# Norm of the next super-tile emitted inside the FFN's second down-projection, in 256-column steps

### Which function is being tuned?

```python
def rmsnorm(x, g):
    xf = x.astype(jnp.float32)
    y = xf * lax.rsqrt(jnp.mean(xf * xf, axis=-1, keepdims=True) + EPS)
    return (y * g.astype(jnp.float32)).astype(x.dtype)

def modulated_norm(x, g, mod, k):
    return rmsnorm(x, g) * (1 + scale) + shift      # shift, scale from mod[:, 3k], mod[:, 3k+1]

def swiglu(x, w_gu, w_down):
    g, u = jnp.split(x @ w_gu, 2, axis=-1)
    return (jax.nn.silu(g) * u) @ w_down

def ffn_sublayer(h, g, mod, k, w_gu, w_down):
    return h + FFN_RES * gate_of(mod, k) * swiglu(modulated_norm(h, g, mod, k), w_gu, w_down)
```

### What does the change do?

The norm of a super-tile becomes a list of steps of 256 columns, with buffers of its own (`nhb`). The steps of super-tile 0 run before its weights are loaded; those of super-tile 1 are emitted during the down-projection of super-tile 0's second half, after the odd output chunks, up to three in each tile (two in the last call). The load goes from SyncE's queue to ScalarE's, the square from ScalarE to GpSimd, the sum's banks from 4 and 5 to 0 and 1. The halves become 11 and 11 blocks, so that each ends with a group of one block.

```diff
--- before.py
+++ after.py
@@ -461,6 +461,33 @@
             if barrier:
                 S.barrier()
 
+    def norm_steps(self, l, k, tiles, offs, hn, hn_b, bufs):
+        S = self.S
+        nhb, sq, rs = bufs
+        steps = []
+        cnt = [0]
+        for ti, (off, n, j) in enumerate(tiles):
+            for sub in range(n // 256):
+                def step(ti=ti, off=off, j=j, sub=sub):
+                    i = cnt[0]
+                    cnt[0] += 1
+                    b = nhb[i % 2]
+                    r = rs[i % 2]
+                    m = 256
+                    a0 = off + sub * 256
+                    S.dma("act", b[:, :, :], self.hsv(self.hs, a0, m), writes=[b], sembuf=b)
+                    S.op("pool", lambda e: e.tensor_tensor(out=sq[:, :, :], in0=b[:, :, :], in1=b[:, :, :], op=ALU.mult), reads=[b], writes=[sq])
+                    ss = self.PB[i % 2]
+                    S.mm([lambda e, c=c: e.matmul(ss[:, :m], self.ones_b[:], sq[:, c, :], start=(c == 0), stop=(c == NCH - 1)) for c in range(NCH)], reads=[sq, self.ones_b], writes=[ss])
+                    S.op("act", lambda e: e.activation(out=r[:, :], in_=ss[:, :m], func=AF.Sqrt, scale=1.0 / D, bias=self.eps_t[:]), reads=[ss, self.eps_t], writes=[r])
+                    S.op("dve", lambda e: e.reciprocal(out=r[:, :], in_=r[:, :]), reads=[r], writes=[r])
+                    S.op("dve", lambda e: e.tensor_tensor(out=b[:, :, :], in0=b[:, :, :], in1=r[:, :].unsqueeze(1).to_broadcast([128, NCH, m]), op=ALU.mult), reads=[b, r], writes=[b])
+                    o = offs[ti] + sub * 256
+                    for c in range(NCH):
+                        S.op("act", lambda e, c=c: e.activation(out=hn[:, c, o:o + m], in_=b[:, c, :], func=AF.Identity, scale=self.GS[:, l, k, c, j:j + 1], bias=self.mod_ap(l, 3 * k, c, j)), reads=[b, self.GS, self.modT], writes=[hn_b[ti]], skip_self=(c > 0 or sub > 0))
+                steps.append(step)
+        return steps
+
     def down(self, l, act, nk, wdram, gate_m, coef, tiles, offs, act_b=None):
         S = self.S
         with ExitStack() as esl:
@@ -497,14 +524,15 @@
             cur.append(t)
             tot += t[1]
         supers.append(cur)
-        HALVES = [(0, 12), (12, 10)]
-        NA = 12
+        HALVES = [(0, 11), (11, 11)]
+        NA = 11
         with ExitStack() as esf:
             act = S.sb("act", [128, NA, self.STMAX], BF16, esf)
             hn = S.sb("hn", [128, NCH, self.STMAX], BF16, esf)
             hbs = [S.sb(f"hb{i}", [128, NCH, 512], F32, esf) for i in range(2)]
-            sq = S.sb("sq", [128, NCH, 512], BF16, esf)
-            rs = [S.sb(f"rs{i}", [128, 512], F32, esf) for i in range(2)]
+            nhb = [S.sb(f"nhb{i}", [128, NCH, 256], F32, esf) for i in range(2)]
+            sq = S.sb("sq", [128, NCH, 256], BF16, esf)
+            rs = [S.sb(f"rs{i}", [128, 256], F32, esf) for i in range(2)]
             wg = [S.sb(f"wg{i}", [128, NCH, 256], BF16, esf) for i in range(2)]
             wu = [S.sb(f"wu{i}", [128, NCH, 256], BF16, esf) for i in range(2)]
             sg = [S.sb(f"sg{i}", [128, 512], BF16, esf) for i in range(2)]
@@ -518,24 +546,33 @@
             cnt = 0
             grp = 0
             hcnt = 0
-            for st in supers:
-                offs = []
-                o = 0
+
+            def offs_of(st):
+                offs, o = [], 0
                 for t in st:
                     offs.append(o)
                     o += t[1]
-                self.norm_pass(l, k, st, offs, hn, hn_b, bufs=(hbs, sq, rs), barrier=False)
-                for (j0, nj) in HALVES:
+                return offs
+
+            pending = self.norm_steps(l, k, supers[0], offs_of(supers[0]), hn, hn_b, (nhb, sq, rs))
+            for si, st in enumerate(supers):
+                offs = offs_of(st)
+                for f in pending:
+                    f()
+                pending = []
+                nxt = self.norm_steps(l, k, supers[si + 1], offs_of(supers[si + 1]), hn, hn_b, (nhb, sq, rs)) if si + 1 < len(supers) else []
+                for hi, (j0, nj) in enumerate(HALVES):
                     for gi, g0 in enumerate(range(0, nj, 2)):
+                        nb = min(2, nj - g0)
                         s_ = grp % 2
                         grp += 1
                         c0 = (j0 + g0) * 128
-                        S.dma("pool", wg[s_][:], wgu[:, c0:c0 + 256].rearrange("(c p) n -> p c n", p=128), writes=[wg[s_]], sembuf=wg[s_])
-                        S.dma("pool", wu[s_][:], wgu[:, DFF + c0:DFF + c0 + 256].rearrange("(c p) n -> p c n", p=128), writes=[wu[s_]], sembuf=wu[s_])
+                        S.dma("pool", wg[s_][:, :, :nb * 128], wgu[:, c0:c0 + nb * 128].rearrange("(c p) n -> p c n", p=128), writes=[wg[s_]], sembuf=wg[s_])
+                        S.dma("pool", wu[s_][:, :, :nb * 128], wgu[:, DFF + c0:DFF + c0 + nb * 128].rearrange("(c p) n -> p c n", p=128), writes=[wu[s_]], sembuf=wu[s_])
                         if gi == 1:
                             for ch in range(2):
                                 S.dma("pool", wdh[ch][:, :nj, :], wdn[j0 * 128:(j0 + nj) * 128, ch * 512:(ch + 1) * 512].rearrange("(j p) n -> p j n", p=128), writes=[wdh[ch]], sembuf=wdh[ch])
-                        for jj in range(2):
+                        for jj in range(nb):
                             jx = g0 + jj
                             for ti, (off, n, j) in enumerate(st):
                                 o = offs[ti]
@@ -547,18 +584,25 @@
                                 S.mm([lambda e, c=c: e.matmul(pu[:, :n], wu[s_][:, c, jj * 128:(jj + 1) * 128], hn[:, c, o:o + n], start=(c == 0), stop=(c == NCH - 1)) for c in range(NCH)], reads=[wu[s_], hn_b[ti]], writes=[pu])
                                 S.op("act", lambda e: e.activation(out=sgb[:, :n], in_=pg[:, :n], func=AF.Silu), reads=[pg], writes=[sgb])
                                 S.op("dve", lambda e: e.tensor_tensor(out=act[:, jx, o:o + n], in0=sgb[:, :n], in1=pu[:, :n], op=ALU.mult), reads=[sgb, pu], writes=[act_b[ti]], skip_self=True)
+                    last_half = hi == len(HALVES) - 1
+                    per_tile = -(-len(nxt) // len(st)) if (last_half and nxt) else 0
                     for ti, (off, n, j) in enumerate(st):
                         o = offs[ti]
                         b = hbs[hcnt % 2]
                         hcnt += 1
                         S.dma("sp", b[:, :, :n], self.hsv(self.hs, off, n), reads=[hsd[off]], writes=[b], sembuf=b)
+                        issued = 0
                         for oc in range(NCH):
                             py = self.PB[4 + oc % 4]
                             w = wdh[oc // 4]
                             cs = (oc % 4) * 128
                             S.mm([lambda e, jj=jj: e.matmul(py[:, :n], w[:, jj, cs:cs + 128], act[:, jj, o:o + n], start=(jj == 0), stop=(jj == nj - 1)) for jj in range(nj)], reads=[w, act_b[ti]], writes=[py])
                             S.op("dve", lambda e: e.scalar_tensor_tensor(out=b[:, oc, :n], in0=py[:, :n], scalar=gt[:, oc, j:j + 1], in1=b[:, oc, :n], op0=ALU.mult, op1=ALU.add), reads=[py, gt] + ([b] if oc == 0 else []), writes=[b], skip_self=True)
+                            if last_half and nxt and issued < per_tile and oc % 2 == 1:
+                                nxt.pop(0)()
+                                issued += 1
                         S.dma("sp", self.hsv(self.hs, off, n), b[:, :, :n], reads=[b], writes=[hsd[off]], sembuf=b)
+                pending = nxt
             S.barrier()
 
     def proj(self, l):
```

### What did one profiled run look like?

The page is one execution under the profiler, slowest core; times in us unless marked ns, Lnnn a source line. Parts: engine busy times, 40 slices in busy tenths (PEclk is TensorE's granted clock), DMA queues, the critical chain, the costliest instruction groups (busy, mean ns, idle before and its releaser), DMA issues.

```text
span 13465.5 us, 127793 instructions; the slowest of 8 cores (13368.9 to 13465.5 us)
## 1 busy us (share of the span) xinstructions
PE 9505.6 (71%) x43776; PEld 4227.7 (31%) x43776; DVE 3105.0 (23%) x3160; ACT 4401.6 (33%) x7997; POOL 854.5 (6%) x764
## 2 busy tenths in 40 slices
PE   8768785526777777668786878552677777758695
PEld 8733342203222222233343334221322222223242
DVE  0022223332122222222222222333211112222222
ACT  0020202333666666220202020223366666611111
POOL 0000001132000000000000000113200000000000
PEclk9888897765888888889898989776588888879897
DMA  4544233300000000344334523330000000053344
GB/s 137 171 100 125 61 98 105 91 37 8 21 11 1 11 1 1 94 91 111 72 103 91 127 66 96 103 97 23 10 19 11 1 11 1 1 147 86 97 86 144
DMA packets 715012, 896.00 MB, mean 67 GB/s; under 512 B 113168, under 2 KB 423056, under 8 KB 710288
## 3 DMA queue, kind: packets, MB, share of 16 engines
q1 hardware_dynamic: 444176, 722.14, 16.2%
q0 software_dynamic: 270208, 165.69, 8.9%
HBM read 788.01 MB, written 265.42 MB: 78 GB/s over the span
## 4 chain that ended last, share of the span: by engine, by line
PE 61%; DMA 12%; issue 8%; DVE 8%; ACT 8%; POOL 2%; SPq 1%; DVEq 0%; ACTq 0%; POOLq 0%
PE pb L546 9%; PE pb L547 9%; PE pb L559 7%; DMA hb<-hs 7%; PE pb L861 6%; PE pb L850 5%; PE pb L862 4%; PE pb L863 4%; PE pb L402 4%; PE pb L864 4%; ACT hn L460 2%; PE pb L610 2%; DVE hb L457 2%; DMA hbd<-hs 2%; ACT sq L452 1%
## 5 line engine op out<-in xcount | busy, mean ns | idle before, releaser
L559 PE MATMUL pb<-act,wd 128*128 128x512 bf16 (+1 forms) x6160 | 1397.0, 392 | 383.2 <-DVE hb L560 383.2
L859 ACT ACTIVATE df_pt<-pb 128x512 bf16<-128x512 f32 x2184 | 1302.7, 596 | 777.3 <-PE pb L851 745.8
L546 PE MATMUL pb<-hn,wg 128*128 128x512 bf16 (+1 forms) x6160 | 1414.0, 373 | 54.4 <-ACT sg L548 54.4
L548 ACT ACTIVATE sg<-pb 128x512 bf16<-128x512 f32 (+1 forms) x770 | 444.9, 579 | 2977.1 <-PE pb L546 2977.0
L547 PE MATMUL pb<-hn,wu 128*128 128x512 bf16 (+1 forms) x6160 | 1401.5, 370 | 0.0
L860 ACT ACTIVATE df_pt<-pb 128x512 bf16<-128x512 f32 x2184 | 1291.4, 591 | 0.0
L861 PE MATMUL pb<-df_pt,df_v 128*128 128x512 bf16 x2184 | 863.5, 395 | 371.6 <-ACT df_pt L860 273.6
L559 PEld LDWEIGHTS pb<-act,wd 128*128 128x128 bf16 x6160 | 628.3, 103 | 1149.3 <-issue 543.5
L549 DVE TENSOR_TENSOR act<-sg,pb 128x512 bf16<-128x512 bf16 (+1 forms) x770 | 511.0, 664 | 2055.0 <-PE pb L547 1996.6
L868 DVE RECIPROCAL df_r<-pb 128x512 f32<-128x512 f32 (+1 forms) x68 | 221.9, 3263 | 3022.2 <-PE pb L863 3022.1
L850 PE MATMUL pb<-df_q,df_k 64*128 64x512 bf16 x2184 | 885.1, 405 | 21.2 <-DMA df_q<-dqs 21.2
(11 more groups left out here) (166 smaller groups left out, 9498.3 us busy)
## 6 DMA issues: line engine op xcount, KB each, us to landing
hb<-hs SPq DMA_DIRECT2D x112, 2048.0 KB, 12.8
hs<-hb SPq DMA_DIRECT2D x64, 2048.0 KB, 8.1
wa<-w_ada SPq DMA_DIRECT2D x36, 2048.0 KB, 10.0
wg<-ffn_w_gu POOLq DMA_DIRECT2D x88, 512.0 KB, 6.2
wu<-ffn_w_gu POOLq DMA_DIRECT2D x88, 512.0 KB, 7.9
hbd<-hs SPq DMA_DIRECT2D x16, 2048.0 KB, 14.4
hs<-hbd SPq DMA_DIRECT2D x16, 2048.0 KB, 8.5
wd<-ffn_w_down POOLq DMA_DIRECT2D x16, 1536.0 KB, 27.6
```

Of the source, the lines that this page charges most:

```text
L546: S.mm([lambda e, c=c: e.matmul(pg[:, :n], wg[s_][:, c, jj * 128:(jj + 1) * 128], hn[:, c, o:o + n], start=(c == 0), stop=(c == NCH - 1)) ...
L559: S.mm([lambda e, jj=jj: e.matmul(py[:, :n], w[:, jj, cs:cs + 128], act[:, jj, o:o + n], start=(jj == 0), stop=(jj == nj - 1)) for jj in r ...
L859: S.op("act", lambda e: e.activation(out=pt[:, 0:n], in_=pa[:, :n], func=AF.Exp, scale=0.125), reads=[pa], writes=[pt])
```

### How fast was the old version?

| | before |
|---|---|
| time, median of 2 runs | 13463.69 us (13461.15 to 13466.23) |
| profiled execution, its own time | 13467.17 us |
| profiled execution, span of the slowest core | 13465.5 us (others from 13368.9 us) |
| TensorE busy | 9505.6 us, 71% |
| ScalarE, VectorE, GpSimd busy | 4401.6, 3105.0, 854.5 us |
| TensorE idle before the norm's sums (L454, 53 tiles, 35 of them in FFNs) | 1015.2 us, released by ScalarE's square |
| TensorE idle before the down-projection (L559) | 383.2 us, released by VectorE's L560 |

### What did the forecast say?

It took TensorE's waits for the serial norm steps as the bound: 13464 us before, plus 390 for first norms and 45 for boundaries (435), gave 13899, say 13890 us. Range 13700 to 14030; slower by over 2% 0.79.

### Did it help?

New time over old: 1.0099, so slower.

The changed kernel takes 13551.02 us (median of 11 runs, 13524.19 to 13602.39), the kernel before on the same chips 13415.43 us (10 runs): a ratio of 1.0099, 95% interval 1.0083 to 1.0114. It is slower by 1.0%, about 135 us. The forecast was 13890 us.

The account below looks back on a forecast made before the run.

Parts of the forecast that it names:

- The main cause of the slowdown: First super-tile of each FFN call: nothing covers its eight serial norm steps, 193 us against about 95.
- weight loads that stand behind the squares on GpSimd's queue: Start of each FFN call: the first weight loads queue behind the norm's squares on GpSimd; no separate size given.
- the length of one step: One 256-column norm step: 15.4 us of compute plus a 9 us load, 24 us, where 512 columns took 22.
- this overlap: Load of a norm step against the eight activations of the step before: two buffers overlap nothing, steps are serial.
- The load was put at 9 us: 1 MB load of a norm step: between 6.2 us (512 KB) and 12.8 us (2 MB), say 8.5, with issue 9.
- The square on GpSimd: Square in each norm step: 2.16 ns an element on GpSimd, 4.4 us for 2048, against 1.89 us on ScalarE.
- The boundaries: Second down-projection to next super-tile: about 238 us against 218, three times +20; last call gains about 15; together +45.
- a wait that was said to stay: Waits for the residual load, forecast to stay as before; no size given.
- TensorE's order: Second down-projection: TensorE runs in order and stops at each norm step's sum until ready; nine steps last 216 us.
- The new split of the halves: FFN halves of 11 and 11 blocks: moves products between the halves but adds none, counted as nothing.
- norms of the first super-tiles: Uncovered first norm of each of the four FFN calls: +98 us each, four times +390.
- The strongest way to the other side: Loads 5 us, square 3, step 19: first norms +58 each, boundaries -25 each, about 13600 us; within 2% had 0.19.

### Why was the prediction wrong?

The direction was right, the size was not: 13890 us was forecast with a range from 13700 us, and 13551 us was measured, 1.0% slower instead of 3%. Of the miss of 339 us, 48 us lie in the start: 13464 us came from two runs of the kernel before, ten gave 13415 us. The rest is a growth of 435 us that was summed, where 135 us were measured.

**The main cause of the slowdown was named rightly.** Nothing covers the norm of a call's first super-tile, and its new form is a serial chain of eight steps, because each load stands on ScalarE's queue behind instructions of the step before. On one core that norm grew from 94.9 to 142.7 us in the first call, and by 187 us over the four calls (179 us in the mean of the eight cores). Two runs show the cause. With the first super-tile normed as before and the rest of the change kept, the kernel took 13374 us. With the new steps kept and only the loads of the first super-tile issued from SyncE's queue, it took 13370 us and that norm 93.3 us. Both are about 180 us under the changed kernel and about 0.5% under the kernel before. The other reason that was given, weight loads that stand behind the squares on GpSimd's queue, weighs little: in the whole execution TensorE waited 14.4 us for gate and 2.0 us for up weights.

**The failed step is the length of one step: 24 us were summed, 16.4 us measured.** Three terms were too long.
- "The load of each step sits on ScalarE's queue behind the eight activations of the step before" was read as: it starts when they have ended. The trace shows the load issued 0.2 us after the first of the eight had begun (744.58 after 744.36 us), so 3.8 us of activations run beside it; this overlap had been put at nothing. As these rows read, what holds such a load back is the instruction before it that is still waiting to start, here the first activation waiting for VectorE's product; activations that already run do not.
- The load was put at 9 us with its issue, between a 512 KB load of 6.2 us and a 2 MB load of 12.8 us. It lands in 5.2 us, and the square begins 5.5 us after the issue. The 512 KB load casts and comes from GpSimd's queue; 60 of the 112 loads of 2 MB are issued right behind a store. With that store alone in flight they landed in 12.4 us (median of 39), with nothing else in flight in 7.7 us (median of 26). Neither was a bound for a load that runs alone. The row to take was the kernel's own load of a 256-column tile at the boundary of the first call, with nothing else in flight (tile `hb` of the kernel before, core 4, SyncE, 1406 to 1408 us):

```profile
L126 SPq DMA_DIRECT2D hb<-hs x1: 359/359/359, 1407.1 to 1407.1; - x1
...
DMA to landing us min/median/max: 5.1/5.1/5.1
```

  The Trainium skill, page "DMA: Bandwidth & Descriptors", section "Bandwidth", gives 6.15 us of transfer for 1 MB, issued from GpSimd with the pair's other core idle. The loads here, issued from ScalarE with all cores at work, landed 5.2 us after their issue, so they came out shorter than that.
- The square on GpSimd was put at 4.4 us by a product of two different tiles (2.16 ns an element). It took 3.60 us, 1.76 ns an element. A product of a tile with itself stood in the trace of before at 1.71 ns an element (4352 elements in 7438 ns); that was the row to take:

```profile
L717 POOL TENSOR_TENSOR lru_m<-lru_lg 128x4352 f32<-128x4352 f32 x2 | 14.9, 7438 | 0.0
```

Of the 24.4 us that the terms gave, 3.8 us go to the overlap, 3.5 us to the load and 0.8 us to the square, which leaves 16.3 us.

**The boundaries gain instead of losing.** Three were forecast to cost 20 us each (a chain of 216 us and a last tile of 25 us, which make 241 us and not the 238 us that were counted, against 218 us) and the last to gain 15. On one core they took 204.1, 204.0, 202.2 and 176.3 us instead of 211.6, 210.5, 213.0 and 195.4 us. In the first, the chain ended 159 us after the down-projection began, since a step takes 16.4 us and not 24, but 45 us followed it and not 25: the last tile stood 18.3 us for its residual sum, a wait that was said to stay and had been 6 us there. TensorE's order does bite as said: it stops at nine sums for 79.7 us, and the sums lie 18.7 us apart inside the down-projection where the steps alone take 16.4. Still it hides more than it costs: with the steps moved behind the down-projection the kernel took 13729 us, 178 us more, and that boundary took 243.2 us.

**The new split of the halves is worth nothing either way.** It was counted as nothing; alone it took 13431 us against 13424 us, a ratio of 1.0004 (0.9991 to 1.0017). It only moves work: over four calls, in the mean of the cores, the first down-projections lost 13 us and the boundaries, which hold the second ones, gained 13 us.

**The sum, term by term.** Over the four calls, in us, measured in the profiled executions:

| term | forecast | one core | mean of the eight cores |
|---|---|---|---|
| norms of the first super-tiles | +390 | +187 | +179 |
| boundaries | +45 | -44 | -58 |
| first down-projections | 0 | -6 | -13 |
| second super-tiles | 0 | -15 | -19 |
| four calls | +435 | +122 | +89 |

The measured time is that of the slowest core. Over all runs the mean of the eight cores grew by 103 us, from 13394 to 13497 us (18 and 12 runs), and the slowest core by more, because the cores lie further apart: it is 51 us above the mean in the changed kernel and 35 us in the kernel before. Why they do is not shown. That the one core's 122 us come close to the measured 135 us is luck in part.

**The range failed with the step.** The strongest way to the other side was seen: loads of 5 us and a square of 3 us, so a step of 19 us and 13600 us in all. It lay outside the range, and the likeliest case had taken the longer value of both terms. That its growth of about 132 us meets the measured 135 us is luck too: it missed the overlap and had +58 us for each first norm and -25 us for each boundary, where the mean of the cores gives +45 and -15 us. The Trainium skill, page "DMA: Bandwidth & Descriptors", section "Issuing engines are not separate DMA queues", says that issuing from several engines saves only the sequencer's time for the issue, which is usually small. The trace agrees on the issue, 0.37 us. The place of the issue in an engine's order is another matter: it is worth about 180 us over four calls.

### What carries over to other kernels?

A second buffer gives no overlap when the load that fills it stands, in program order, behind an instruction that waits for the step before; put such loads on a queue whose earlier instructions do not wait (16.4 us a step became 10.5 us here), or hoist them by a step (not tried here). When work is moved under another stage, look also at the first round, which has no stage to hide under: its chain must be as short as the one it replaces. Price a load or an elementwise operation by a single row that is like it in size, in kind (queue, cast or none, one source or two) and in what else is in flight, not by a median over unlike ones.

### What did the runs show of the hardware?

- A load on ScalarE's queue is issued while ScalarE still computes: 0.2 us after the first of eight activations began, 3.8 us before the last one ended.
- What a load takes depends on what else moves. With nothing else in flight on its core, a 1 MB load of `hs` landed in 5.1 us (median of 5) and a 2 MB load in 7.7 us (median of 26). Issued 0.46 us behind a store of 2 MB, a 1 MB load took 9.7 us and a 2 MB load 12.4 us (median of 39; all in the kernel before, core 4).
- GpSimd's square and VectorE's product shut each other out. The square takes 3.60 us alone; begun 0.2 us into a VectorE product of 2.29 us it took 5.55 us (3.60 + 1.95, where 2.08 us of the product were left), and begun 0.7 us before a product's end it took 4.16 us (3.60 + 0.56). The product stayed at 2.29 us there. The other way round, a product begun 1.0 us into a square took 4.73 us (2.29 + 2.44, where 2.58 us of the square were left), and the square stayed at 3.60 us (the run with the first loads on SyncE's queue, core 4, third call):

```profile
7023.72 3.60 POOL L479 TENSOR_TENSOR sq<-nhb 128x2048 bf16<-128x2048 f32 x1 [3.70 <-DMA nhb<-hs]
7024.74 4.73 DVE L484 TENSOR_TENSOR nhb<-nhb,rs 128x2048 f32<-128x2048 f32 x1 [0.17 <-DVE rs L483]
```

  The Trainium skill, page "SBUF — State Buffer", section "SBUF: two separate sides", says that the two engines share a port pair as an exclusive lock, that a VectorE operation with two inputs in SBUF takes part in it against a GpSimd operation that reads SBUF, and that whichever starts first holds it for its whole instruction. These rows agree.
